# Sums of weight blocks kept in the gate and product buffers, and a raw ring that counts loads alone

## The diff under test

The sums of a four are written to `g_sb` (outer) and `h_sb` (inner), which are free until the four's products are combined. The splits of these two groups read from there, after a semaphore `sums_made`. The raw ring counts loads alone (`load_index`), so a load waits for the split of the load four loads earlier. `left_out` is cut off `fours_out`, at a step that with this order of groups is the same one.

```diff
--- before.py
+++ after.py
@@ -110,12 +110,35 @@
 CHUNK_GROUPS = len(CHUNK_ORDER)
 SUMS_PER_CHUNK = FOURS + 4 + 1
 LAST_FOUR = max(o for o, (kind, _) in enumerate(CHUNK_ORDER) if kind == "inner")
+LEFT_DONE = max(o for o, (kind, _) in enumerate(CHUNK_ORDER) if kind in ("left", "inner"))
 FFN_GROUPS = 2 * G_D + (FF_CHUNKS - 1) * CHUNK_GROUPS + CHUNKS * KF // TILES
 MIXER_GROUPS = 15 * G_D + CHUNKS * (2 * G_D + 2 + 6) + CHUNKS * G_D
 FFN_AT = [FIRST_GROUPS + CHUNKS * G_D]
 FFN_AT.append(FFN_AT[0] + FFN_GROUPS + MIXER_GROUPS)
 ALL_GROUPS = FFN_AT[1] + FFN_GROUPS
-KIND = {at + 2 * G_D + o: kind for at in FFN_AT for o, (kind, _) in enumerate(CHUNK_ORDER)}
+FOUR_AT = [o for o, (kind, _) in enumerate(CHUNK_ORDER) if kind == "four_left"]
+LOOPS = [at + 2 * G_D for at in FFN_AT]
+KIND = {at + o: kind for at in LOOPS for o, (kind, _) in enumerate(CHUNK_ORDER)}
+CHUNK_LOADS = sum(kind not in ("outer", "inner") for kind, _ in CHUNK_ORDER)
+
+
+def load_index(m):
+
+    n = m
+    for at in LOOPS:
+        if m >= at:
+            chunks, o = divmod(min(m - at, (FF_CHUNKS - 1) * CHUNK_GROUPS), CHUNK_GROUPS)
+            n -= chunks * (CHUNK_GROUPS - CHUNK_LOADS)
+            n -= sum(kind in ("outer", "inner") for kind, _ in CHUNK_ORDER[:o])
+    return n
+
+
+def place_of_load(n, below):
+
+    m = below - 1
+    while KIND.get(m) in ("outer", "inner") or load_index(m) != n:
+        m -= 1
+    return m
 
 
 
@@ -179,7 +202,7 @@
 
 def outer_tiles(m):
 
-    left, right = m % RING, (m + 1) % RING
+    left, right = load_index(m) % RING, load_index(m + 1) % RING
     blocks = (TILES * left, TILES * right + 1)
     if blocks[0] < blocks[1]:
         return slice(blocks[0], blocks[1] + 1, blocks[1] - blocks[0]), 0
@@ -192,7 +215,7 @@
 
 
     def __init__(self):
-        self.n = dict(group=0, unit=0, job=0, chunk=0, ready=0, score=0, value=0, turn=0, paired=0, sums=0)
+        self.n = dict(group=0, unit=0, job=0, chunk=0, ready=0, score=0, value=0, turn=0, paired=0, sums=0, load=0, made=0)
         self.turn, self.adds = None, {}
 
     def target(self, what, more=0, times=1, ring=1):
@@ -411,6 +434,7 @@
         out_a, out_v, out_sent = sem("out_a"), sem("out_v"), sem("out_sent")
         four_summed, four_rounded, four_ready = sem("four_summed"), sem("four_rounded"), sem("four_ready")
         q1_copied, q_free, gate_ready, sum_step = sem("q1_copied"), sem("q_free"), sem("gate_ready"), sem("sum_step")
+        sums_made = sem("sums_made")
 
         block = ctx.enter_context(nc.Block())
 
@@ -427,10 +451,12 @@
             at = Place()
 
             def load(w, k, col, width=W, extra=None):
-                slot = at.n["group"] % RING
-                if at.n["group"] >= RING:
-
-                    sp.wait_ge(lo_ready, at.target("group", 1 - RING))
+                n = load_index(at.n["group"])
+                slot = n % RING
+                if n >= RING:
+
+                    before = place_of_load(n - RING, at.n["group"])
+                    sp.wait_ge(lo_ready, at.target("group", before + 1 - at.n["group"]))
                 rows = w[k * TILES * P:(k + 1) * TILES * P, :].rearrange("(t p) n -> p t n", p=P)
                 main = width - (HEADS if extra is not None else 0)
                 cols = slice(col, col + main) if isinstance(col, int) else bass.ds(col, main)
@@ -1153,15 +1179,22 @@
                     return
                 width = LAT2 if LAT2_FIRST <= m < LAT2_END else W
                 slot = m % RING
-                target = raw_target(m)
-                if at.turn is not None:
-                    target = target + at.turn * (16 * at.adds["group"] // RING)
-                act.wait_ge(raw_in[slot], target)
+                if KIND.get(m) in ("outer", "inner"):
+                    at.n["made"] += 1
+                    act.wait_ge(sums_made, at.target("made"))
+                    source = g_sb if KIND[m] == "outer" else h_sb
+                else:
+                    place = load_index(m)
+                    target = raw_target(place)
+                    if at.turn is not None:
+                        target = target + at.turn * (16 * at.adds.get("load", at.adds["group"]) // RING)
+                    act.wait_ge(raw_in[place % RING], target)
+                    source = raw[:, place % RING, :, :]
                 if m >= RING:
 
                     act.wait_ge(group_used, at.target("group", n + 1 - RING))
                 tiles = slice(1, 2) if KIND.get(m) == "four_right" else slice(0, TILES)
-                nc.scalar.activation(whi[:, slot, tiles, 0:width], raw[:, slot, tiles, 0:width],
+                nc.scalar.activation(whi[:, slot, tiles, 0:width], source[:, tiles, 0:width],
                                      ACT.Copy).then_inc(hi_ready, 1)
 
             def groups(count, last_split=True):
@@ -1179,6 +1212,7 @@
                     yield j
                 at.n["unit"] += 2
                 at.n["paired"] += 1
+                at.n["load"] += CHUNK_LOADS
 
             def unit_ready():
 
@@ -1480,14 +1514,15 @@
                         act.wait_ge(four_summed, 1 if first_one else 2)
                         nc.scalar.activation(four_hi, four_raw, ACT.Copy).then_inc(four_rounded, 1)
                 at.n["turn"] = EX_FFN1 if first_one else EX_FFN2
-                for i in at.loop(act, FF_CHUNKS - 1, dict(group=CHUNK_GROUPS, unit=2, chunk=1, turn=1, paired=1)):
+                for i in at.loop(act, FF_CHUNKS - 1, dict(group=CHUNK_GROUPS, unit=2, chunk=1, turn=1, paired=1,
+                                                          load=CHUNK_LOADS, made=2 * FOURS)):
                     for j in paired():
                         if j == 5:
                             turned_hi(h_hi, i * 4, h_back[:])
                         if j == LAST_FOUR:
                             unit_ready()
                             nc.scalar.activation(g_sb[:, 0, :], q1[:], ACT.Copy).then_inc(q1_copied, 1)
-                        if j == LAST_FOUR + 2:
+                        if j == LEFT_DONE + 2:
                             act.wait_ge(acc_free[at.n["unit"] % 2], at.target("unit", 0, 2, 2) + 2)
                             for half in range(HALVES):
                                 last = nc.scalar.activation(g_sb[:, half, :], g_sb[:, half, :], ACT.Silu,
@@ -1634,7 +1669,7 @@
                     outer_sums(m + 1)
                 tiles = slice(1, 2) if KIND.get(m) == "four_right" else slice(0, TILES)
                 dve.wait_ge(hi_ready, at.target("group", n + 1))
-                nc.vector.tensor_tensor(wlo[:, slot, tiles, 0:width], raw[:, slot, tiles, 0:width],
+                nc.vector.tensor_tensor(wlo[:, slot, tiles, 0:width], split_source(m)[:, tiles, 0:width],
                                         whi[:, slot, tiles, 0:width].bitcast(F32), ALU.subtract).then_inc(lo_ready, 1)
                 if sums_next:
                     inner_sums(m + 1)
@@ -1643,32 +1678,37 @@
 
             def raw_filled(m):
 
-                target = raw_target(m)
+                n = load_index(m)
+                target = raw_target(n)
                 if at.turn is not None:
-                    target = target + at.turn * (16 * at.adds["group"] // RING)
-                dve.wait_ge(raw_in[m % RING], target)
+                    target = target + at.turn * (16 * at.adds.get("load", at.adds["group"]) // RING)
+                dve.wait_ge(raw_in[n % RING], target)
 
             def outer_sums(m):
 
                 raw_filled(m)
                 raw_filled(m + 1)
                 dve.wait_ge(lo_ready, at.target("group", m - 1 - at.n["group"]))
-                slot = (m + 2) % RING
-                nc.vector.tensor_tensor(raw[:, slot, :, :], raw_blocks[:, outer_tiles(m)[0], :],
-                                        raw[:, (m + 1) % RING, 0, :].unsqueeze(1).to_broadcast([P, TILES, W]),
-                                        ALU.add).then_inc(raw_in[slot], 16)
+                nc.vector.tensor_tensor(g_sb[:], raw_blocks[:, outer_tiles(m)[0], :],
+                                        raw[:, load_index(m + 1) % RING, 0, :].unsqueeze(1).to_broadcast([P, TILES, W]),
+                                        ALU.add).then_inc(sums_made, 1)
+                at.n["made"] += 1
 
             def inner_sums(m):
 
-                raw_filled(m + 2)
-                dve.wait_ge(lo_ready, at.target("group", m - at.n["group"]))
-                slot = (m + 3) % RING
-                at.n["sums"] += 1
-                nc.vector.tensor_tensor(raw[:, slot, 0, :], raw[:, (m + 2) % RING, outer_tiles(m)[1], :],
-                                        raw[:, (m + 1) % RING, 1, :], ALU.add).then_inc(sum_step, 1)
-                dve.wait_ge(sum_step, at.target("sums"))
-                nc.vector.tensor_tensor(raw[:, slot, 1, :], raw[:, slot, 0, :], raw[:, m % RING, 1, :],
-                                        ALU.add).then_inc(raw_in[slot], 16)
```

(22 more changed lines are left out.)

## The computation

```python
def swiglu(x, w_gate, w_up, w_down):
    return (jax.nn.silu(x @ w_gate) * (x @ w_up)) @ w_down

def second_block(x, ...):
    x = x + 0.5 * swiglu(rmsnorm(x, ffn1_norm), ffn1_w_gate, ffn1_w_up, ffn1_w_down)
    x = x + hybrid_mixer(rmsnorm(x, mix_norm), ...)
    x = x + 0.5 * swiglu(rmsnorm(x, ffn2_norm), ffn2_w_gate, ffn2_w_up, ffn2_w_down)
    return rmsnorm(x, final_norm)
```

## Baseline

| | before |
|---|---|
| median of 3 runs | 2666.16 us (2665.12 to 2667.31) |
| profiled execution: time, span | 2666.6 us, 2664.8 us |
| PE busy | 2597.6 us (97%) |
| DVE busy | 1769.4 us (66%) |
| ACT busy | 1259.4 us (47%) |
| granted PE clock, mean | 0.996 |
| mean DMA rate | 211 GB/s |

### One profiled run, no edit

The page is one execution under the profiler, slowest core; times in us unless marked ns, Lnnn a source line. Parts: engine busy times, 40 slices in busy tenths (PEclk is TensorE's granted clock), DMA queues, the critical chain, the costliest instruction groups (busy, mean ns, idle before and its releaser), DMA issues.

```text
span 2664.8 us, 32709 instructions
## 1 busy us (share of the span) xinstructions
PE 2597.6 (97%) x11549; PEld 2132.5 (80%) x11549; DVE 1769.4 (66%) x2077; ACT 1259.4 (47%) x1464; POOL 202.7 (8%) x345
## 2 busy tenths in 40 slices
PE   9999999999999999999999999999999899999998
PEld 8888888777777778888888888888877777778887
DVE  7766766887778765556555665555677787776554
ACT  5544554554444444444444554444454444444333
POOL 0121100000000000001100410000000000000000
PEclk9999999999999999999999999999999999999999
DMA  7887775565665676668765676666765556657554
GB/s 220 258 252 234 216 231 170 195 207 189 219 206 197 202 231 213 207 211 259 244 210 175 215 226 210 208 209 208 220 199 189 197 199 207 200 190 259 194 193 158
DMA packets 280067, 561.53 MB, mean 211 GB/s; under 512 B 22826, under 2 KB 25784, under 8 KB 279720
## 3 DMA queue, kind: packets, MB, share of 16 engines
q1 hardware_dynamic: 257120, 489.61, 56.4%
q0 software_dynamic: 22208, 70.19, 8.5%
q10 hardware_dynamic: 648, 0.52, 0.1%
HBM read 526.02 MB, written 34.22 MB: 210 GB/s over the span
## 4 chain that ended last, share of the span: by engine, by line
PE 54%; issue 22%; DMA 11%; DVE 9%; ACT 2%; POOL 1%; DVEq 0%; ACTq 0%; SPq 0%; POOLq 0%
PE acc L635 45%; DMA raw<-in_ffn_w_up 7%; DVE wlo L1637 6%; PE acc L747 2%; PE acc L754 2%; PE acc L750 2%; DMA raw<-in_ffn_w_gate 2%; ACT whi L1164 2%; DMA qk<-turn_dram 1%; DMA turn_dram<-turned_s 1%; DVE raw L1667 1%; PE s_ps L854 1%; DVE raw L1657 1%; PE tr L770 1%; DMA turn_dram<-mix_turned 1%
## 5 line engine op out<-in xcount | busy, mean ns | idle before, releaser
L1637 DVE TENSOR_TENSOR wlo<-raw,whi 128x1024 fp32r<-128x1024 f32 (+2 forms) x1009 | 1191.9, 1200 | 763.4 <-ACT whi L1164 756.2
L1164 ACT ACTIVATE whi<-raw 128x1024 fp32r<-128x1024 f32 (+2 forms) x1009 | 1037.4, 1038 | 1113.9 <-PE acc L635 641.2
L635 PE MATMUL acc<-whi,act_hi 128*128 128x512 f32 (+1 forms) x1280 | 348.5, 393 | 0.1
L635 PE MATMUL acc<-whi,act_lo 128*128 128x512 f32 (+1 forms) x1280 | 341.2, 388 | 0.0
L635 PE MATMUL acc<-wlo,act_hi 128*128 128x512 f32 (+1 forms) x1280 | 341.1, 388 | 0.0
L747 PE MATMUL acc<-whi,act_hi 128*128 128x512 f32 x1040 | 294.1, 395 | 44.4 <-ACT whi L1164 44.4
L754 PE MATMUL acc<-wlo,act_hi 128*128 128x512 f32 x1040 | 293.2, 395 | 3.3 <-DVE wlo L1637 3.2
L750 PE MATMUL acc<-whi,act_lo 128*128 128x512 f32 x1040 | 292.3, 394 | 0.0
L635 PEld LDWEIGHTS acc<-whi,act_lo 128*128 128x128 f32 x1280 | 239.2, 188 | 50.4 <-DVEq L1756 0.4
L635 PEld LDWEIGHTS acc<-wlo,act_hi 128*128 128x128 f32 x1280 | 239.3, 188 | 50.1 <-DVE wlo L1637 0.4
L747 PEld LDWEIGHTS acc<-whi,act_hi 128*128 128x128 f32 x1040 | 192.8, 188 | 99.3 <-ACT whi L1164 60.7
(11 more groups left out here) (331 smaller groups left out, 2131.4 us busy)
## 6 DMA issues: line engine op xcount, KB each, us to landing
raw<-in_w_in SPq DMA_DIRECT2D x280, 512.0 KB, 4.4
raw<-in_ffn_w_gate SPq DMA_DIRECT2D x176, 512.0 KB, 5.2
raw<-in_ffn_w_up SPq DMA_DIRECT2D x176, 512.0 KB, 4.6
raw<-in_ffn_w_down SPq DMA_DIRECT2D x176, 512.0 KB, 4.6
raw<-in_w_out SPq DMA_DIRECT2D x64, 512.0 KB, 4.8
turn_dram<-h_turned POOLq DMA_DIRECT2D x25, 512.0 KB, 2.9
h_back<-turn_dram POOLq DMA_DIRECT2D x100, 128.0 KB, 2.9
raw<-in_w_sg_out SPq DMA_DIRECT2D x24, 512.0 KB, 4.2
```

The source lines that it names most:

```text
L635: return nc.tensor.matmul(pair[:, half, 0:width], left[:, j * TILES + t, half * P:(half + 1) * P], right[:, (first_group + j) % RING, t, 0 ...
L1164: nc.scalar.activation(whi[:, slot, tiles, 0:width], raw[:, slot, tiles, 0:width], ACT.Copy).then_inc(hi_ready, 1)
L1637: nc.vector.tensor_tensor(wlo[:, slot, tiles, 0:width], raw[:, slot, tiles, 0:width], whi[:, slot, tiles, 0:width].bitcast(F32), ALU.subtr ...
```

## On the chip

The edit saved 2.6% of the run time.

| | before | after |
|---|---|---|
| median | 2665.81 us (2665.12 to 2667.31, 4 runs) | 2595.80 us (2594.76 to 2596.35, 4 runs) |
| span of the profiled execution | 2664.8 us | 2593.6 us |
| PE busy | 2597.6 us (97%) | 2576.0 us (99%) |
| granted PE clock, mean | 0.996 | 1.0 |
| ratio after/before | | 0.9736, 95% interval 0.9719 to 0.9753 |

What follows compares the result with a forecast made beforehand. TensorE's matmuls were taken as the bound, about 42 us of each 47.1 us turn, the rest waiting. Taking 3.4 us off each of 20 turns, 68 us, gave 2598 us, 2578 to 2630 in 8 cases of 10.

Steps and rivals of the forecast that it cites:

- Its frame: FFN loops: a turn takes 47.1 us, its 186 matmuls need about 42; some 5 us a turn, 100 in all, is waiting.
- the stops it counted: TensorE waits around the second four: 1.98, 0.62 and 0.51 us; with restarts 3.5 to 4 us a turn.
- all 68 us: Whole forecast gain in the two FFN loops: 3.4 us off each of 20 turns.
- The loads behind these stay as they are: In each FFN turn, loads behind those of groups 8 to 11 were claimed unchanged; no size given.
- The long stop: TensorE's 1.98 us behind a turn's first four, from one late load; 2 us a turn, 2626 us if only it went.
- The sums cost the same on VectorE: Sums in the FFN loops: claimed no change in their VectorE cost, so little is added.
- The rival: Earlier loads crowd returning transposed activations, VectorE's chain becomes the limit: each turn 0.5 us longer, 2676 us; slower, chance 0.03.

## Review

### Why the time came out as predicted, and which steps were wrong

**The size was right, in part by luck.** The prediction took 3.4 us off each of 20 turns and gave 2598 us (2578 to 2630); measured are 2595.8 us. The two loops became 73.6 us shorter, 3.7 us a turn. Its frame held: 186 matmuls at the unstopped rate need 42 us, a turn took 47.1 us, and the difference was nearly all waiting for loads and for the splits behind them. A turn now takes 43.1 us. It was right that the stops it counted would go; it was wrong about what removes them. It credited all 68 us to earlier loads of groups 8 to 11 of a turn (of 20, numbered from 0). Making only these four wait as before costs 9.2 us; the rest came from four other loads and from a wait on VectorE, which it had left out. That what it left out and what it credited too highly came to nearly the same is luck.

**The main cause.** A turn has 20 groups, numbered from 0 here: left groups 0 to 3, the first four (4 to 7), left groups 8 and 9, the second four (10 to 13), right groups 14 to 19. Before, each four put two sums into the four places of the raw ring, so eight of the 16 loads of a turn could leave only when a later group was split. With sums in buffers of their own these eight leave earlier. Making all eight wait as before, with the sums left where they are, gives 2651.8 us: the distance of the loads is 56.0 of the 70.0 us. The other part is a wait on VectorE: an inner sum no longer overwrites the place that the split ahead of it reads, and need not wait for its end. With this wait put back as well the kernel takes 2667.3 us, against 2666.6 us of the kernel before beside it. Beyond these two, no effect of the other buffers shows in the time.

**"The loads behind these stay as they are" was wrong, and it was the step that mattered.** The prediction followed groups 8 to 11 and left out the first four right groups, 14 to 17, whose loads also leave earlier. Holding these four alone costs 43.4 us; holding 8 to 11 alone costs 9.2 us. The miss most likely came from reading the ring for the groups next to the first four only, not for all 20 of a turn.

**The long stop was put down to its nearest cause.** The trace before showed TensorE standing 1.98 us in front of group 8 for a load that left when the first split of the four was done, and the prediction gave that load 2 us a turn (2626 us if only it were early). With only that load early the kernel takes 2634.1 us, 17.7 us below the one with none early (the rest of its distance from the kernel before is the VectorE wait); with only that load held it takes 2604.1 us, 8.3 us above the changed kernel. Its wait was the same as before in that last run, and there was no stop: VectorE was now on time, and the split that it waits for came 1.8 us before the first four and not level with it. VectorE had been late because the right groups' loads of the turn before were late: the transposition that ends VectorE's work on a turn starts 7.9 us ahead of the next first four (median of 20 turns) in every kernel in which these loads leave early, and 6.5 to 6.6 us ahead in every one in which they do not, whatever groups 8 to 11 do. The line that ends a wait names who came last, not who made it late.

**"The sums cost the same on VectorE" was half right.** Each still takes 0.69 and 1.2 us. What changed is when they start. From the outer sum to the split behind the inner sums a four took 3.85 us of VectorE before and takes 3.58 us now (means of the 40 fours), 10.8 us in all. 0.19 us of the 0.27 is the inner sum, which started 1.32 us after the start of the split ahead before and starts 1.13 us after it now; 0.08 us lies between the two halves of the inner sum. Putting the wait back made a four 3.85 us again, but nearly all of it ahead of the inner sum, so what the 0.08 us belongs to stays open. That run cost 15.5 us and not 10.8. Part of the rest can be the clock: the mean granted clock of its runs was 0.996, as before the change, and 0.998 to 0.999 without the wait, which is worth about 5 us (an estimate: 0.002 of 2660 us). The Trainium skill, "VectorE: DVE Perf Modes", section "The DRAIN you can't avoid", says of chained copies that a semaphore after each costs nothing extra. Here the wait does cost: 1.34 or 1.44 us from start to start with it, 1.13 without, and the measurement decides. In the changed kernel with its early loads the wait was not tried; what it would cost there is open.

**The rival was seen at work, and did not win.** The prediction's way to a slower kernel was that earlier loads crowd the turned activations' way back. They do: their transfers land in 4.9 us at the median and not 2.9, and ScalarE waits 47.7 us for them over the run, not 15.0. TensorE hardly notices while VectorE ends a turn early. With the right loads 14 to 17 held, the transposition came 1.7 us later relative to the next four in the turn looked at, and then ScalarE's wait (4.09 us) did stop TensorE, for 1.22 us. There the rival has a price: with groups 9 to 11 held as well the kernel is 5.1 us faster (2634.1 us, not 2639.2), and ScalarE waits 19.9 us and not 77.8. The longest stop of the kernel before, 4.63 us, was of this kind too: ScalarE had stood 5.54 us for turned activations.

```profile
2109.94 1.15 ACT L1244 ACTIVATE h_hi<-h_back 128x512 f32 x2 [5.54 <-DMA h_back<-turn_dram]
...
2112.09 1.68 PE L747 MATMUL acc<-whi,act_hi 128*128 128x512 f32 x4 [4.63 <-ACT whi L1164]
```

**The sum in TensorE's own terms.** Its waits in the loops fell by 50.4 us (56.8 to 6.4), but its busy time fell by 21.6 us too. Part of that is the clock. In windows of 2 us over both loops before, the granted clock is lower at five places, each behind a stop of 1.9 to 4.6 us in front of a left group, for instance (the third line is of another of the five):

```profile
658.00:660.00 2.00, 2.00 (x6) 1.59 (x7) 2.00 (x3) 2.00 (x4) 0.00 (x0) 0.63 0.78 302
660.00:662.00 2.00, 2.00 (x7) 1.58 (x6) 1.76 (x3) 1.40 (x2) 0.00 (x0) 0.52 0.01 4
...
2158.00:2160.00 2.00, 2.00 (x6) 1.52 (x6) 1.80 (x3) 1.31 (x2) 0.00 (x0) 0.50 0.00 1
```

The columns are the window, its length, the busy time (and count) of PE, PEld, DVE, ACT and POOL, then the granted clock, the DMA share and GB/s. Window length times missing clock adds up to 8.5 us; after the change no window of the loops shows any. A granted clock of 0.50 is the lower of the two levels, 1.2 GHz. The first four matmuls behind the stop at 658.00 take 1.67 us, and 1.20 us behind a stop at full clock. The 12 matmuls behind the stop took 4.4 us (658.00 to 662.44), and 12 take 2.7 us elsewhere. The Trainium skill, "TensorE: Matmul & The Clock Gate", section "Wait — 56ns, not 53.3ns?", gives 426.7 ns from start to start for 512 columns at that level and 215.7 ns at the full one. The trace agrees: 4.4 us for 12 are 370 ns each, between the two, as the granted clock was 0.63 and 0.52 for four of these microseconds. Of the remaining 13 us of busy time a part is most likely stops too, hidden by the modelled ends: a matmul is drawn 0.39 us long where the next one starts after 0.23, so each stop looks about 0.16 us too short. The loops had 66 stops before and have 17 now, which makes about 8 us (an estimate); the other 5 us stay open. No run tested this part.

### What to carry to other kernels

When a ring's places are given back, write down for every load of the whole cycle what it waited for and what it waits for now; the load that pays most need not be next to the place that was freed, nor in front of the longest stop. In a loop in which several engines take turns, the longest stop shows where lateness comes out, not where it is made: hold one early load at a time, and see which of them brings it back. And a temporary that is written into a place another instruction of the same engine has just read buys a wait for that instruction's end; a quarter of a microsecond 40 times, on the busiest helper engine, went with 15 us here.

### What the runs showed of the hardware

- A VectorE tensor_tensor starts sooner behind another one when it does not wait for its end: 1.13 us from start to start in all 40 places, against 1.34 or 1.44 us with the wait, behind a split drawn as 1.21 us long.
- The 512 KB loads of the gate and up weights land in 4.6 and 4.3 us at the median in the changed kernel, no slower than before (5.2 and 4.6), although the loops move 219 to 222 GB/s and not 202 to 206. The 128 KB transfers that bring the turned activations back on the other queue land in 4.9 us and not 2.9. The mean rate does not explain that: with the load of group 8 alone held the loops still move 216 to 219 GB/s and these transfers land in 3.3 us; with the right loads held the loops move 205 to 208 GB/s and they land in 4.7 us. It matters which weight loads leave just then.
- Stops of TensorE of the same length are followed by a lower granted clock in some cases and not in others: of two stops of 1.91 us, the one that ended at 2155.91 was, and the one that ended at 2342.70 was not. 5 of the 20 turns before the change show it, behind stops of 1.91, 1.98, 2.01, 2.11 and 4.63 us.
